# Attention scores as stacked one-pass products, and decay blocks exponentiated from the bank

**Profiler page.** How to read it: one execution, slowest core, us unless ns; L and a number is a source line. 1 busy time by engine, 2 the same in 40 slices (tenths; PEclk the granted TensorE clock), 3 DMA queues, 4 the chain that set the end, 5 groups by cost and what they waited for, 6 DMA issues and landing times.

```text
span 2016.0 us, 25015 instructions
## 1 busy us (share of the span) xinstructions
PE 1942.9 (96%) x8654; PEld 1558.9 (77%) x8654; DVE 957.9 (48%) x1099; ACT 837.3 (42%) x1072; POOL 791.4 (39%) x353
## 2 busy tenths in 40 slices
PE   2999999998999999999999999999999999999998
PEld 1777777776788888888888888777776688888886
DVE  6666666666534343223443422446676634344323
ACT  2566666663355554223222322355656322322221
POOL 4222222224344444443444444442322344444443
PEclk9999999999899999999999999899999999999999
DMA  6233333332223222222222223222222122222331
GB/s 275 105 124 122 125 123 122 122 125 75 73 94 104 94 94 99 100 94 94 94 94 97 101 99 110 76 81 73 73 73 72 64 84 96 102 94 94 105 104 73
DMA packets 54324, 202.59 MB, mean 100 GB/s; under 512 B 6032, under 2 KB 6160, under 8 KB 53392
## 3 DMA queue, kind: packets, MB, share of 16 engines
q1 hardware_dynamic: 54288, 202.10, 28.6%
HBM read 199.98 MB, written 2.10 MB: 100 GB/s over the span
## 4 chain that ended last, share of the span: by engine, by line
PE 94%; DVE 3%; POOL 1%; DMA 1%; issue 1%; ACT 1%; SPq 0%; DVEq 0%; POOLq 0%; ACTq 0%
PE bank L551 27%; PE bank L556 27%; PE bank L552 27%; PE bank L844 1%; PE bank L800 1%; PE bank L801 1%; PE bank L802 1%; PE bank L662 1%; PE bank L636 1%; PE bank L833 1%; DVE MIX L1257 1%; PE bank L671 1%; POOL SS L456 1%; DMA XT<-in_xt 1%; PE bank L869 0%
## 5 line engine op out<-in xcount | busy, mean ns | idle before, releaser
L464 POOL TENSOR_TENSOR WL<-ring,WH 128x1024 fp32r<-128x1024 f32 x309 | 755.0, 2444 | 1159.6 <-ACT WH L945 1159.4
L551 PE MATMUL bank<-HH,WL 128*128 128x512 f32 x1864 | 744.3, 399 | 9.8 <-ACT HH L966 4.4
L552 PE MATMUL bank<-HH,WH 128*128 128x512 f32 x1864 | 730.8, 392 | 0.0
L945 ACT ACTIVATE WH<-ring 128x1024 fp32r<-128x1024 f32 x317 | 335.6, 1060 | 946.9 <-PE bank L556 877.8
L556 PE MATMUL bank<-HL,WH 128*128 128x512 f32 x1864 | 464.1, 391 | 0.9 <-DVE HL L1257 0.8
L551 PEld LDWEIGHTS bank<-HH,WL 128*128 128x128 f32 x1864 | 353.1, 189 | 93.0 <-issue 13.6
L552 PEld LDWEIGHTS bank<-HH,WH 128*128 128x128 f32 x1864 | 353.3, 190 | 76.2 <-issue 4.3
L556 PEld LDWEIGHTS bank<-HL,WH 128*128 128x128 f32 x1864 | 351.0, 188 | 76.2 <-DVE HL L1257 3.3
L551 PE MATMUL bank<-FH,WL 128*128 128x512 f32 x544 | 211.7, 389 | 0.0
L552 PE MATMUL bank<-FH,WH 128*128 128x512 f32 x544 | 211.6, 389 | 0.0
L556 PE MATMUL bank<-FL,WH 128*128 128x512 f32 x544 | 135.0, 389 | 0.0
(11 more groups left out here) (266 smaller groups left out, 1810.5 us busy)
## 6 DMA issues: line engine op xcount, KB each, us to landing
ring<-in_stream SPq DMA_DIRECT2D x365, 512.0 KB, 3.3
ARENA<-in_ada SPq DMA_DIRECT2D x6, 1024.0 KB, 18.0
XT<-in_xt SPq DMA_DIRECT2D x1, 2048.0 KB, 12.0
result<-XT SPq DMA_DIRECT2D x4, 512.0 KB, 2.7
vec<-in_vec SPq DMA_DIRECT2D x1, 220.0 KB, 2.5
```

The source lines that it names most:

```text
L464: nc.gpsimd.tensor_tensor(WL[:, slot, :], ring[:, u % RING, :], WH[:, slot, :].bitcast(F32), ALU.subtract).then_inc(w_low, 1)
L551: mm(out_ap, part(WL, base, loc, k), xh(k), start=(start and k == 0), stop=False)
L552: mm(out_ap, part(WH, base, loc, k), xh(k), start=False, stop=False)
L945: A(WH[:, split_at(base, loc)[1], :], ring[:, u % RING, :], ACT.Copy).then_inc(w_high, 1)
```

**Timings so far.**

| what | value |
|---|---|
| time, median of 3 runs (lowest to highest) | 2017.79 us (2017.76 to 2018.01) |
| time of the profiled execution | 2017.69 us |
| its span | 2016.0 us |
| mean granted TensorE clock, share of full speed | 0.989 |
| busy: TensorE / weight loads / VectorE / ScalarE / GpSimd | 96% / 77% / 48% / 42% / 39% |
| share of the chain that ended last: TensorE / VectorE | 94% / 3% |
| longest wait of TensorE, at the start, for the first norm's sums | 31.2 us |

**Task.**

```python
def rms_norm(x, w):
    return x * rsqrt(mean(x * x, -1) + 1e-5) * w

# SSD, one head: a_cs is the running sum of dt * a over the tokens
decay = exp(where(causal, a_cs[l] - a_cs[s], -inf))        # l >= s
y     = ((C @ B.T) * decay) @ (x * dt) + d_skip * x
# attention, one head, chunks of 64 that see 8 chunks to the left
s = q @ k.T * 64 ** -0.5 + bias[relative position]
o = softmax(where(visible, s, lowest)) @ v
```

**Patch.**

- Q and K of a pair are no longer kept as fp32 tiles Q2 and K2. For each of the two heads, KA holds K's one-pass high part in one half of the partitions and its low part in the other half; QA holds Q's high part in both halves; QB holds Q's low part in one half, zeros in the other. A score block is QA x KA + QB x KA, two one-pass products of 128 rows in place of one fp32 product of 64 rows.
- The distances of the off-diagonal decay blocks are no longer computed on VectorE: ScalarE takes their exponential straight from the bank with the negated running sum as bias. VectorE computes and bounds the four diagonal blocks only; ScalarE takes their exponential in two instructions.
- The inverse norms are spread over the partitions by four products with a broadcast column as weights and the identity as moving data, in place of one product with a diagonal matrix that VectorE built.
- The final norm's last two tiles are scaled on ScalarE ahead of time and multiplied on GpSimd; the output leaves in five transfers, in another order.

```diff
-                return mm(bank[b][:, :], ones[:, :], RT[:, :], start=True, stop=True)
+                for t in range(NT):
+                    last = mm(bank[b][:, t * P:(t + 1) * P], RS[:, NT + t:NT + t + 1].to_broadcast([P, P]), ident[:, :],
+                              start=True, stop=True)
+                return last
...
-                        first = mm(bank[b][:, c:c + w], N["Q2"][hh * 64:(hh + 1) * 64, i * P:(i + 1) * P],
-                                   N["K2"][hh * 64:(hh + 1) * 64, 0:w], start=(i != 0), stop=False, skip_group_check=True)
+                        first = mm(bank[b][:, c:c + w], N[f"QA{hh}"][:, i * P:(i + 1) * P], N[f"KA{hh}"][:, 0:w],
+                                   start=(i != 0), stop=False, skip_group_check=True)
+                        mm(bank[b][:, c:c + w], N[f"QB{hh}"][:, i * P:(i + 1) * P], N[f"KA{hh}"][:, 0:w],
+                           start=False, stop=False, skip_group_check=True)
...
-                pe.wait_ge(r["qk_evac"], 2 * t + 1)
+                pe.wait_ge(r["q_high"], 4 * t + 4)
+                pe.wait_ge(r["q_low"], 2 * t + 4)
                 spread_cs(0, 0, 3)
...
-                pe.wait_ge(r["qk_evac"], 2 * t + 2)
+                pe.wait_ge(r["k_high"], 2 * t + 2)
+                pe.wait_ge(r["k_low"], 2 * t + 2)
                 scores(0)
...
             sum_squares(5)
+            spread(1).then_inc(rs_again, 1)
...
-                A(N["Q2"], bank[4][:, :], ACT.Copy, scale=0.125).then_inc(r["qk_evac"], 1)
+                for to in (0, 1):
+                    for hh in (0, 1):
+                        half = slice(64 * (hh ^ to), 64 * (hh ^ to) + 64)
+                        A(N[f"QA{hh}"][half, :], bank[4][64 * hh:64 * (hh + 1), :], ACT.Copy, scale=0.125).then_inc(r["q_high"], 1)
...
-                    A(N[f"ED{hh}"], N[f"ED{hh}"], ACT.Exp).then_inc(r["ed_done"], 1)
+                    ED = N[f"ED{hh}"]
+                    for i in range(NT - 1):
+                        A(ED[:, SEG_OFF[i] + P:SEG_OFF[i] + SEG_W[i]], bank[b][:, (i + 1) * P:S], ACT.Exp,
+                          bias=N["NCST"][:, bass.ds(t * 2 + (i * 16 + 8 * a + hh), 1)]).then_inc(r["ed_done"], 1)
+                    two = ED[:, 0:2 * S].rearrange("p (a n) -> p a n", a=2)[:, :, 0:P]
+                    A(two, two, ACT.Exp).then_inc(r["ed_done"], 1)
+                    A(ED[:, SEG_OFF[3]:SEG_OFF[2] + P], ED[:, SEG_OFF[3]:SEG_OFF[2] + P], ACT.Exp).then_inc(r["ed_done"], 1)
...
-                A(N["K2"], bank[6][:, :], ACT.Copy).then_inc(r["qk_evac"], 1)
+                for hh in (0, 1):
+                    half = slice(64 * hh, 64 * (hh + 1))
+                    A(N[f"KA{hh}"][half, :], bank[6][half, :], ACT.Copy).then_inc(r["k_high"], 1)
...
+            for k in (6, 7):
+                act.wait_ge(res_done, 8 * 5 + k + 1)
+                A(CV[:, k - 6, :], tile_of(XT, k), ACT.Copy, scale=v("final_norm_2", k)).then_inc(out_scaled, 1)
             norm(5, eps2)
+            act.wait_ge(rs_again, 1)
+            A(SQ[:, :], bank[1][:, :], ACT.Copy).then_inc(rs_beside, 1)
...
-                TT(RT[:, :].rearrange("p (i m) -> p i m", m=P), ident[:, :].unsqueeze(1).to_broadcast([P, NT, P]),
-                   RS[:, NT:2 * NT].unsqueeze(2).to_broadcast([P, NT, P]), ALU.mult).then_inc(diag_done, 1)
...
+            def q_low(t):
+                dve.wait_ge(r["q_high"], 4 * t + 4)
+                for hh in range(2):
+                    half = slice(64 * hh, 64 * (hh + 1))
+                    STT(N[f"QB{hh}"][half, :], bank[4][half, :], 0.125, N[f"QA{hh}"][half, :].bitcast(F32),
+                        ALU.mult, ALU.subtract).then_inc(r["q_low"], 1)
+
+            def k_low(t):
+                dve.wait_ge(r["k_high"], 2 * t + 2)
+                for hh in range(2):
+                    half, other = slice(64 * hh, 64 * (hh + 1)), slice(64 * (1 - hh), 64 * (2 - hh))
+                    TT(N[f"KA{hh}"][other, :], bank[6][half, :], N[f"KA{hh}"][half, :].bitcast(F32),
+                       ALU.subtract).then_inc(r["k_low"], 1)
...
-                        V.tensor_scalar(N[f"ED{hh}"][:, SEG_OFF[i]:SEG_OFF[i] + SEG_W[i]], bank[b][:, i * P:S],
+                        V.tensor_scalar(N[f"ED{hh}"][:, SEG_OFF[i]:SEG_OFF[i] + P], bank[b][:, i * P:(i + 1) * P],
...
                 distance(0, 1, 4)
+                k_low(t)
                 select(1, 0, t)
...
                     taps(0, 3, t + 1)
+                    q_low(t + 1)
...
-            for k in range(KD):
+            for k in range(KD - 2):
                 STT(tile_of(XT, k), tile_of(XT, k), v("final_norm_2", k), bank[SUM_BANK[5]][:, :], ALU.mult, ALU.mult).then_inc(h_mul, 1)
```

More of the change, by code:

```diff
@@ L37 @@
 UNIT = BLOCKS * P
-ARENA_COLS = 26 * S + 400
+ARENA_COLS = 26 * S + 464
 EPS1 = 1e-6
@@ L168, in program @@
             PARTS = mixers.enter_context(nc.sbuf_tensor("PARTS", [P, 2 * TRI], F32R))
+        with ExitStack() as stacks:
+            STACKS = stacks.enter_context(nc.sbuf_tensor("STACKS", [P, 6 * S], F32R))
         with ExitStack() as outputs:
@@ L203, in program @@
         SQ = sb("SQ", [P, S])
-        RT = sb("RT", [P, S])
         RS = sb("RS", [P, S])
@@ L237, in mixer2_tiles @@
             d["CT"] = t(2 * S)
+            d["Q2"] = t(S)
+            d["K2"] = t(S)
             d["GS"] = t(2 * TRI)
@@ L246, in mixer2_tiles @@
             d["PT1"] = t(TRI)
-            d["Q2"] = t(S)
-            d["K2"] = t(S)
             d["V2"] = t(S)
@@ L251, in mixer2_tiles @@
             d["CST"] = t(64)
+            d["NCST"] = t(64)
             d["mx"] = t(4)
@@ L262, in mixer2_tiles @@
             d["BC"] = d["ED0"][:, 0:S]
+            for at, n in enumerate(("QA0", "QA1", "KA0", "KA1", "QB0", "QB1")):
+                d[n] = tile_of(STACKS, at)
             d["XS"] = [CG[:, 0, :], CG[:, 1, :]]
@@ L329, in program @@
         rc_done = sem("rc_done")
-        dg_done = sem("dg_done")
+        rs_again = sem("rs_again")
+        rs_beside = sem("rs_beside")
+        out_scaled = sem("out_scaled")
+        out_mul = sem("out_mul")
         rs_done = sem("rs_done")
@@ L357, in program @@
                  "g_mm g_evac g_mask xs_conv xs_tap xs_silu xs_tr xd_done sel_done csb_done "
-                 "dd_done ed_done mm_done y_mm y_skip z_silu yz_done yss_done qk_evac v_evac v_tr pv_mm "
+                 "dd_done ncst ed_done mm_done y_mm y_skip z_silu yz_done yss_done q_high q_low k_high k_low v_evac v_tr pv_mm "
                  "s_mm s_add s_max s_neg s_exp s_rec s_nrm t_mm t_evac o_high o_low "
-                 "yms yrt yrc ydg yrs ynorm").split()
+                 "yms yrt yrc yrs ynorm").split()
         r = {n: sem("m2_" + n) for n in names}
@@ L421, in _ @@
             all_split(U_OUT2, N_UNITS - RING - U_OUT2)
[L422 to L425, removed]
+            for first, end in ((0, 1), (1, 2), (2, 4), (6, 8), (4, 6)):
+                if first == 6:
+                    sp.wait_ge(out_mul, 2)
+                else:
+                    sp.wait_ge(h_mul, H_MUL_BEFORE[N_RES - 1] + end)
+                sp.dma_start(out[:, first * S:end * S], XT[:, first * S:end * S]).then_inc(out_s, 16)
+            sp.wait_ge(out_s, 16 * 5)
         @block.gpsimd
@@ L520, in _ @@
             split_units(U_OUT2 + 4, N_UNITS)
+            pool.wait_ge(out_scaled, 2)
+            pool.wait_ge(rs_beside, 1)
+            for k in (6, 7):
+                nc.gpsimd.tensor_tensor(tile_of(XT, k), CV[:, k - 6, :], SQ[:, :], ALU.mult).then_inc(out_mul, 1)
         @block.tensor
@@ L584, in sum_squares @@
                 last.then_inc(ms_done, 1)
-                pe.wait_ge(dg_done, n + 1)
+                pe.wait_ge(rc_done, n + 1)
                 spread(SUM_BANK[n]).then_inc(rs_done, 1)
@@ L597, in _ @@
             token_sums(7).then_inc(ms_done, 1)
-            pe.wait_ge(dg_done, 1)
+            pe.wait_ge(rc_done, 1)
             spread(7).then_inc(rs_done, 1)
@@ L910, in pair @@
                     turn(1)
-                    pe.wait_ge(r["ydg"], 1)
+                    pe.wait_ge(r["yrc"], 1)
                     spread(4).then_inc(r["yrs"], 1)
@@ L1168, in _ @@
             A(N["CST"], bank[5][:, 64:128], ACT.Copy).then_inc(r["tr_evac"], 1)
+            A(N["NCST"], bank[5][:, 64:128], ACT.Copy, scale=-1.0).then_inc(r["ncst"], 1)
             A(N["CSH"], N["CS"], ACT.Copy).then_inc(r["cs_done"], 1)
@@ L1180, in finished, with decay @@
                     act.wait_ge(unit_done, t * PAIR_UNITS + (U_PAIR + loc + 1))
-                def decay(a, hh):
+                def decay(a, hh, b):
+                    act.wait_ge(r["ncst"], 1)
                     act.wait_ge(r["dd_done"], 16 * t + 8 * a + 4 * hh + 4)
-                    A(N[f"ED{hh}"], N[f"ED{hh}"], ACT.Exp).then_inc(r["ed_done"], 1)
+                    ED = N[f"ED{hh}"]
[5 more added lines that the diff above has]
+                    A(ED[:, SEG_OFF[3]:SEG_OFF[2] + P], ED[:, SEG_OFF[3]:SEG_OFF[2] + P], ACT.Exp).then_inc(r["ed_done"], 1)
```

(29 more changed lines are left out.)

**Effect.** Faster: a run takes 0.75% less time than it did.

| what | before | after |
|---|---|---|
| time, median (lowest to highest) | 2017.9 us (2017.76 to 2019.54, 4 runs) | 2002.43 us (2001.63 to 2004.36, 4 runs) |
| ratio after / before, 95% interval | | 0.9925 (0.9914 to 0.9937) |
| profiled execution: time / span | 2017.69 / 2016.0 us | 2001.63 / 1999.9 us |
| mean granted TensorE clock | 0.989 | 0.992 |
| busy TensorE / VectorE / ScalarE / GpSimd | 1942.9 / 957.9 / 837.3 / 791.4 us | 1927.0 / 955.9 / 855.5 / 795.3 us |

The kernel is 15.5 us faster by the medians. TensorE lost 15.9 us of busy time and is still busy for 96% of the span; VectorE is hardly less busy than before (2 us), and ScalarE has 18 us more.

The account below looks back on a forecast made before the run. The prediction took TensorE to set the time in the four pairs. Its terms, 2017.8 - 12 (scores) - 1.5 (norms) - 0.5 (end) + 0.5 (setup copies), gave 2004.3 us, with 2000.5 to 2010 us holding it 8 times in 10.

Parts of the forecast that it names:

- TensorE sets the time in the pairs, so what it sheds comes off the end: In the four attention/SSD pairs, 58.25 us each between value products, TensorE was taken as the limit; its savings shorten the kernel.
- A score block, the score products of one head, falls from 3.0 to 1.5 us, 12 us in eight: In the pairs, two one-pass products replace the fp32 score product: 3.0 to 1.5 us a block, 12 us saved in 8.
- The norms give 1.5 us: At the norms, dropping VectorE's diagonal saves 1.5 us of TensorE's 5.9 us in four waits; root and reciprocal stay.
- The copies and low parts of Q and K and the five exponentials have about one projection, 5.4 us, of slack, so they count nothing: In the pairs, added ScalarE and VectorE work fits in slack of about one projection, 5.4 us, so nothing was counted.
- The end gives 0.5 us: At the kernel's end, VectorE makes six of eight multiplications and GpSimd two, after a second spread and copy: 0.5 us net saved.
- New setup copies cost 0.5 us: In the setup, newly added copies were claimed to lose about 0.5 us.
- The way to the other side: In the pairs, without slack, copies and low parts cost 5.1 us against 3.0 saved: 2025 us; chance of slower 0.03.

**Why the prediction came out right in the sum and wrong in its terms.**

The kernel was forecast at 2004.3 us and took 2002.43 us. The main cause of the gain is the scores: with nothing but the one-pass scores changed, the kernel took 0.9924 (0.9911 to 0.9936) of the time before, which is all of the whole change's 0.9925. Of the other parts, the new spread of the norms gave 4.4 us (the kernel without it was that much slower), and the decay split (off-diagonal distances moved from VectorE into ScalarE's exponentials) cost 2 to 2.6 us.

- **TensorE sets the time in the pairs, so what it sheds comes off the end.** Right. A pair (the work on two attention and four SSD heads, from one value product to the next) fell from 58.25 to 55.23 us, and to 54.7 us where only the scores were changed. The traces show 1.05 us for 512 fp32 score columns and 0.23 us for a one-pass product of 512 columns, so two one-pass products beat one fp32 product by more than half. The Trainium skill says, in "FP8 and Floating Point Precision", section "TensorE Precision Notes", that true fp32 takes four passes through the array. The traces agree: 1.05 us is about four and a half times 0.23 us.
- **A score block, the score products of one head, falls from 3.0 to 1.5 us, 12 us in eight.** The mechanism was right and the size too small. The fp32 products were 2.93 us of a block that took 3.59 us; the four mask products were left out, and they shrank too, from 0.16 to 0.07 us each. The new block takes 1.66 us, so 1.93 us a block and 15.4 us in eight were shed; 14.3 us of it arrived where the decay was left alone, 12.1 us with it.
- **The norms give 1.5 us.** This term was mis-sized: putting the old spread back cost 4.4 us. The 5.9 us for which TensorE waited on the diagonals were taken as mostly root and reciprocal, which stay. Those are 0.27 and 0.19 us in the chain; the diagonal itself was 1.05 to 1.11 us at two of the norms and 0.70 us at the last. Without it the four waits sum to 2.4 us.
- **The copies and low parts of Q and K and the five exponentials have about one projection, 5.4 us, of slack, so they count nothing.** Nearly right for Q and K: no wait of TensorE for their tiles appears after, and only where VectorE still computed all distances did K's low part stand in a chain that cost 0.2 to 0.3 us a pair. Wrong for the exponentials, and this is the step that failed. In the kernel before, VectorE's multiplications of the decay by the C B blocks ended 2.15 us ahead of TensorE's second decay product of a pair, which needs them; the room was 2.15 us, not 5.4 us. The faster score block took 1.93 us of that away, as TensorE now comes sooner, and ScalarE's two decays became longer, 3.53 against 2.44 us. TensorE now waits 0.75 us a pair there, 3.0 us in all. With the decay put back alone that wait is gone, a pair takes 54.7 instead of 55.23 us, and the kernel took 2000.62 us beside 2003.26 us. The part that moved work from VectorE to ScalarE is thus a loss: VectorE was waiting for ScalarE in that stretch, not the other way.
- **Why five exponentials take longer than one of as many columns.** The columns are the same, 1280. Four more instructions a head add (3.53 - 2.44) / 2 = 0.55 us, 0.14 us each. The table load ahead of the exponentials takes 1.28 us in the trace, in either form, and makes ScalarE start late here. The Trainium skill's "ScalarE: Activation LUTs", section "What ACT_TABLE_LOAD costs", puts a fixed part on every activation, more where the bias is a column per partition, and overlaps of about 93 ns between neighbours. The trace agrees in direction, with 0.14 us for each added instruction. The same section of the Trainium skill gives about 1283 ns for the load, as the trace has it, and a drain of about 1380 ns with it. That drain does not show here: the exponential starts at 1477.04, right behind the load that began at 1475.75.
- **The end gives 0.5 us.** About so in the traces: from the last product of a projection to the end 13.8 us before (2002.2 to 2016.0) and 13.2 us after (1986.7 to 1999.9). The last multiplication ended 1.9 us sooner by that measure, but from there to the end took 4.4 us instead of 3.1 us. This part was not run alone.
- **New setup copies cost 0.5 us.** Not seen: from the fourth norm to the first value product, which holds them and the first pair, the kernel after gained 8.0 - 4.9 = 3.1 us, as much as in a later pair.
- **The way to the other side**, copies and low parts standing in TensorE's path at 5.1 us a pair, did not happen; the path that did grow was the neighbouring one, by 0.75 us.

So two gains were put too low by some 2 and 3 us and one loss of 2 to 2.6 us was not seen. These errors partly cancelled and left 1.9 us; that the time lies so near the forecast is in part luck. What stays open: on the chip where the parts were put back one at a time, the scores' 11.0 us (in which the wait for the decay is already paid) and the norms' 4.4 us make 15.4 us, against 14.8 us for the whole, which fits. But the scores alone (15.3 us by the ratio, on another chip), the norms and the loss on the decay would make 17.1 us, against 15.5 us measured. The intervals of the ratios are about 2.5 us to either side and do not settle this.

**What to carry to other kernels.**

Slack read from the profile before is slack against the work before: when the engine that sets the time gets faster, subtract what it sheds from the slack of every chain that runs beside it, before counting an added instruction as free. Moving work from one helper engine to another pays only if the giver, not the taker, ends last in that stretch; look which of the two idles for the other. And put a whole block's time, from its first piece to the next block, into the sum, not the share of its costliest line.

**What the runs showed of the hardware that was not expected.**

The lower level of TensorE's clock comes and goes at the norms from run to run. In the chain of the changed kernel's first profile the spread ran at the full rate, in that of its second, with the same code, at about half:

```profile
518.78 1.17 PE bank L593 x8
```

```profile
517.24 2.09 PE bank L593 x8
```

The granted clock in the first of these (columns: stretch in us, length, busy time of TensorE, weight loads, VectorE, ScalarE, GpSimd with counts, clock, DMA share, GB/s) fell right behind that product, after two stretches of 2 us in which TensorE had been busy for 1.27 and 0.94 us. It stood at 0.50, the level of 1.2 GHz, with products 0.43 us apart instead of 0.23 us until it came back:

```profile
517.00:519.00 2.00, 1.27 (x10) 1.19 (x10) 0.29 (x2) 0.26 (x1) 2.00 (x1) 1.00 0.01 4
519.00:521.00 2.00, 0.94 (x8) 0.75 (x7) 1.02 (x2) 0.24 (x1) 0.31 (x1) 0.90 0.16 41
521.00:523.00 2.00, 1.37 (x3) 1.16 (x4) 2.00 (x4) 2.00 (x4) 0.00 (x0) 0.50 0.58 221
```

Such a fall also came in the changed kernel at 1636 to 1640 us, with TensorE busy without a gap, behind 24 products of a single column each:

```profile
1636.00:1638.00 2.00, 2.00 (x8) 1.57 (x7) 0.18 (x1) 0.08 (x1) 0.74 (x1) 0.69 0.15 18
1638.00:1640.00 2.00, 2.00 (x7) 1.52 (x6) 0.00 (x0) 0.00 (x0) 0.00 (x0) 0.50 0.69 244
```

In the profile of the kernel before, the same work at 1650 to 1656 us kept the full clock. The fall cost 1.6 us there: the lead of the changed kernel went from 17.1 us (1650.34 against 1633.21) to 15.5 us (1656.69 against 1641.15). Three other profiles have one such fall each behind 24 such products, with a clock of 0.50: that with the scores put back at 1648 to 1650 us, that with the decay put back at 932 to 934 us, and that with the scores alone changed at 934 to 936 us. The remaining three have none. This comes and goes without an edit and is as large as some of the differences read here.

And a bf16 mask product of 128 columns took 0.16 us between fp32 products and 0.07 us between one-pass ones: here the price of a short product went with what stood beside it.
